# Attention heads in pairs: scores and value products on alternating halves of the TensorE array

## Chip, cores and metric

One Trainium2 chip, one core. The metric is the device time of one execution of the program, in microseconds. Before the change three runs took 1611.38, 1611.39 and 1611.91 us; the median is 1611.39.

## What is computed

A mixing block with expert retrieval, and behind it a block of two layers: layer 0 with gated linear attention, layer 1 with sparse attention, both with four heads that attend to a memory of 256 tokens, each followed by a feed-forward net. There are 256 tokens, D = 1024, all in float32. What the change touches is attention, cut here to the lines that matter:

```
MEM_HEADS = 4; MEM_HEAD_DIM = 64; MEM_LEN = 256
NSA_HEADS = 12; NSA_GROUPS = 4; NSA_HEAD_DIM = 64; SEL_BLOCK = 64; SEL_TOPK = 16; WINDOW = 512

def mem_attention(q, mem_kv):                      # in both layers
    s = jnp.einsum('bshd,bmhd->bhsm', qh, kh).astype(jnp.float32) * MEM_HEAD_DIM ** -0.5
    p = jax.nn.softmax(s, axis=-1)
    o = jnp.einsum('bhsm,bmhd->bshd', p, vh.astype(jnp.float32))

def nsa_mixer(q, gates, shared, rel_bias):         # layer 1, 12 heads
    ...
    o_c = jnp.einsum('bgrqk,bgkd->bgrqd', p_c, vc.astype(jnp.float32))   # compressed keys
    ...
    s_s = jnp.einsum('bgrqd,bgqkd->bgrqk', qb, k_sel) + group_bias(d_s)  # selected blocks
    p_s = masked_softmax(s_s, (d_s >= 0)[:, :, None])
    o_s = jnp.einsum('bgrqk,bgqkd->bgrqd', p_s, v_sel.astype(jnp.float32))
    ...
    s_w = jnp.einsum('bgrqd,bgkd->bgrqk', qb, kwb) + common_bias(d_w)    # window
    p_w = masked_softmax(s_w, mask_w)
    o_w = jnp.einsum('bgrqk,bgkd->bgrqd', p_w, vwb.astype(jnp.float32))
    o = gb[..., 0:1] * o_c + gb[..., 1:2] * o_s + gb[..., 2:3] * o_w
```

With 256 tokens there are four blocks of 64 and up to 16 are selected, so the selected part and the window part both see all earlier keys; they differ in keys, values and gate.

## The kernel before

One program holds five instruction streams, written out by hand for the engines; each waits on semaphores that the others raise. TensorE (PE) multiplies into PSUM: four banks (`bank`) used in turn by projections, and a tile `wide` of four banks for attention. ScalarE (ACT) takes exponentials and copies PSUM to SBUF; VectorE (DVE) takes maxima and scales probabilities. The order of the work is the order of the calls in each stream: nothing schedules it. Activations lie transposed, features on the partitions, 128 at a time; so two heads of 64 features share one group of 128 partitions, the first on partitions 0 to 63 and the second on 64 to 127.

A memory head J goes through five steps. `score(J)` on PE: two matmuls (128 tokens each) of 64 rows, 128 stationary and 256 moving columns, into bank J % 2 of `wide`. `maxi(J)` on DVE takes the maximum, `expo(J)` on ACT the exponential with its sum, `probs(J)` on DVE divides. `turn(J)` on PE makes four transposes into bank 2, and `turned(J)` on ACT copies them to SBUF. `values(J)` on PE: four matmuls whose stationary operand holds the 128 value columns of the head and of its neighbour, into bank 3; `summed(J)` on ACT copies the half of the partitions that belongs to the head. Heads 0 to 3 are layer 0, where the steps stand between the levels of the linear attention (`pair(level)` on PE, `decay(n)` on ACT, `decayed(n)` and `keep_pairs(level)` on DVE) and projections (`gla_v`); heads 4 to 7 are layer 1, between projections of 32 matmuls (`queries1`, `keys1`, `values1`).

The sparse heads are 24 jobs, in the order of this table:

```
NSA = [(m, base, tt) for m in range(6) for base in range(2) for tt in range(TT)]
```

m is the pair of heads that share 128 partitions, base which of the two, tt which 128 tokens. A job with tt = 0 sees 128 keys and one with tt = 1 sees 256. `nsa_score(J)` makes two matmuls of 64 rows (selected, window) into bank J % 2; `nsa_max` on DVE adds the bias, moves the scores to SBUF and takes the maximum; `nsa_exp` (ACT), `nsa_probs` (DVE), `nsa_turn` (PE), `nsa_turned` (ACT), `nsa_values` (PE, one matmul for the compressed keys and two or four more) and `nsa_summed` (ACT) follow. A score must wait until the job two before it has been read, a transpose until the copy of the one before, and the values until the results of the job before are copied. The loop on PE runs

```
for J in range(len(NSA)):
    nsa_turn(J)
    if J + 3 < len(NSA):
        nsa_score(J + 3)
    if J:
        nsa_values(J - 1)
    if J in BETWEEN:
        wout1(*BETWEEN[J])
```

where `wout1` is a quarter of one step of the output projection (four matmuls of 256 columns), put between the jobs by the table BETWEEN: 14 pieces in the loop and the last two behind it. Each matmul of the source is two MATMUL records in the profile, each with its LDWEIGHTS; a transpose is one.

Of the kernel before, what the change touches and what calls it, by code (L numbers as in the profile page):

```python
# [5 lines left out]
S = 256  # L6
D = 1024
KT = D // 128
TT = S // 128
# [122 lines left out]
def program(nc, a, out):  # L132
# [4 lines left out]
    with ctx:  # L137
# [189 lines left out]
        nP = take(2, 4, 128)  # L327
# [63 lines left out]
        NSA = [(m, base, tt) for m in range(6) for base in range(2) for tt in range(TT)]  # L391
# [266 lines left out]
        def _(act):  # L658
# [205 lines left out]
            def summed(J):  # L864
                layer, kind, h, tt = JOBS[J]
                mo = job_bufs(layer)[5]
                act.wait_ge(a_o, J + 1)
                lo = 64 * (h % 2)
                copy(mo[lo:lo + 64, h // 2, :], wide[lo:lo + 64, 3, 0:S]).then_inc(a_done, 1)
# [50 lines left out]
            turned(0)  # L920
            expo(2)
            decay(5)
            summed(0)
            turned(1)
            expo(3)
            decay(6)
            summed(1)
# [3 lines left out]
            summed(2)  # L931
            turned(3)
            summed(3)
# [115 lines left out]
            def nsa_turned(J):  # L1049
                blocks = 2 * (NSA[J][2] + 1)  # L1050
                act.wait_ge(n_t, J + 1)
                if J >= 2:
                    act.wait_ge(n_o, J - 1)
                copy(nP[:, J % 2, 0:blocks, :], wide[:, 2, 0:blocks * 128].rearrange("p (a b) -> p a b", b=128)).then_inc(n_c, 1)

            def nsa_summed(J):
                m, base, tt = NSA[J]
                lo = 64 * base
                act.wait_ge(n_o, J + 1)
                copy(naT[lo:lo + 64, m, tt * 128:tt * 128 + 128], wide[lo:lo + 64, 3, 0:128])\  # L1060
                    .then_inc(n_done, 1)

            queries1(0)
            turned(4)
            expo(6)
            queries1(1)
            summed(4)
            turned(5)
            expo(7)
            queries1(2)  # L1070
            summed(5)
# [5 lines left out]
            summed(6)  # L1077
# [4 lines left out]
            summed(7)  # L1082
# [3 lines left out]
            for J in range(len(NSA)):  # L1086
                nsa_turned(J)
                if J:
                    nsa_summed(J - 1)
                if J + 3 < len(NSA):  # L1090
                    nsa_exp(J + 3)
            nsa_summed(len(NSA) - 1)
# [10 lines left out]
        def _(dve):  # L1103
# [447 lines left out]
            maxi(2)  # L1551
            keep_pairs(3)
            decayed(4)
            maxi(3)
            probs(2)
            keep_pairs(4)
# [146 lines left out]
            maxi(6)  # L1703
# [15 lines left out]
            probs(5)  # L1719
# [959 lines left out]
```

## Time and profile before

| | |
|---|---|
| median of three runs | 1611.39 us (1611.38 to 1611.91) |
| span of the profiled execution | 1608.7 us; the profile gives no other time for it, so that 2.7 us of the median lie around the span |
| busy: PE, DVE, ACT, POOL | 1490.8, 944.0, 412.9, 597.0 us |
| granted TensorE clock, mean | 0.994 of full speed |
| layer 0's memory heads | from 887.7 to 916.2 |
| layer 1's memory heads | from 1226.1 to 1290 |
| sparse heads, first score to the end of the projection | 1287.4 to 1378.9 |

How to read it: times are counted from the start of the span. A line number is that of a helper where a helper issues the instruction (L663 is ACT's `copy`). PE is the stream of matmuls and PEld that of the weight loads, which overlap it; a matmul's record also holds the time until its result is out, so that records overlap and the distance from one to the next is shorter than a record.

### The profile page before, as it was taken

How to read it: one execution, taken by the hardware profiler on the slowest of the kernel's cores; microseconds unless marked ns; L12 is line 12 of the kernel's file. 1: busy time of each engine (PE TensorE's matmuls, PEld its weight loads, DVE VectorE, ACT ScalarE, POOL GpSimd, SP SyncE). 2: the span in 40 equal slices, each digit the busy share in tenths (PEclk: the TensorE clock that was granted, in tenths of full speed). 3: DMA queues.
4: the chain of work that ended last, by engine and by line, in shares of the span. 5: the costliest groups of instructions: out<-in, count | busy, mean ns of one | idle time of the engine just before them, and what ended most of it. 6: DMA issues, size and time to landing. Idle time of an engine off the chain costs nothing.

```text
span 1608.7 us, 22053 instructions
## 1 busy us (share of the span) xinstructions
PE 1490.8 (93%) x7680; PEld 1122.0 (70%) x7682; DVE 944.0 (59%) x2391; ACT 412.9 (26%) x1006; POOL 597.0 (37%) x525
## 2 busy tenths in 40 slices
PE   8999899989899877777799999999999999999997
PEld 7999845554445323223247788999998888899997
DVE  5652587666766776676457734555553145555554
ACT  2110223222222232222115521121123145311112
POOL 4860234334344444443333105555520000455551
PEclk9999999999999999999999999999999999999999
DMA  8464699999999999999994227444424220544431
GB/s 334 157 232 166 256 427 427 426 411 427 427 423 426 425 427 427 427 427 390 426 399 163 76 100 283 166 163 170 139 107 156 105 79 1 213 168 157 157 130 39
DMA packets 63383, 420.63 MB, mean 261 GB/s; under 512 B 7340, under 2 KB 7788, under 8 KB 16812
## 3 DMA queue, kind: packets, MB, share of 16 engines
q0 software_dynamic: 38560, 277.19, 41.5%
q1 hardware_dynamic: 24736, 142.35, 24.8%
q8 instruction: 47, 0.77, 0.2%
q14 instruction: 40, 0.33, 0.1%
HBM read 417.28 MB, written 3.45 MB: 262 GB/s over the span
## 4 chain that ended last, share of the span: by engine, by line
PE 66%; DMA 20%; issue 5%; DVE 4%; POOL 3%; ACT 2%; SPq 0%; POOLq 0%; DVEq 0%
DMA arena<-uv_dram,arena 18%; PE bank L2309 15%; PE wide L2349 9%; PE wide L2110 9%; PE bank L1841 6%; PE bank L1867 4%; PE bank L1960 2%; PE bank L1931 2%; POOL arena L503 2%; PE bank L2476 2%; PE bank L1921 2%; PE bank L2277 2%; PE bank L1818 2%; ACT arena L663 1%; PE bank L2132 1%
## 5 line engine op out<-in xcount | busy, mean ns | idle before, releaser
L2110 PE MATMUL wide<-arena 128*128 128x512 f32 x1024 | 473.0, 609 | 95.7 <-ACT arena L663 95.5
L2110 PEld LDWEIGHTS wide<-arena 128*128 128x128 f32 x1024 | 189.7, 193 | 356.5 <-issue 194.2
L1388 DVE CUSTOM_DVE_ANT_0 arena<-arena,wide 128x1024 f32<-128x1024 f32 x256 | 312.5, 1221 | 191.4 <-DMA arena<-uv_dram,arena 186.5
L503 POOL DMA_INDIRECT arena<-uv_dram,arena x256 | 259.4, 1013 | 405.3 <-PE wide L2110 287.8
L663 ACT ACTIVATE arena<-arena 128x2 f32<-128x2 f32 (+4 forms) x205 | 72.2, 354 | 532.8 <-DVE arena L1388 413.4
L1602 DVE SCALAR_TENSOR_TENSOR arena<-arena,prm 128x255 f32<-128x255 f32 (+1 forms) x152 | 126.0, 849 | 55.6 <-ACT arena L663 55.5
L2349 PE MATMUL wide<-arena,wring 128*128 128x256 f32 x704 | 158.6, 379 | 0.0
L2349 PEld LDWEIGHTS wide<-arena,wring 128*128 128x128 f32 x704 | 130.9, 190 | 16.2
L1636 DVE TENSOR_TENSOR arena<-bank,arena 128x128 f32<-128x128 f32 x266 | 73.9, 290 | 105.2 <-PE bank L2309 101.6
L514 POOL TENSOR_TENSOR arena<-arena 128x512 f32<-128x512 f32 x15 | 20.2, 1349 | 280.8 <-ACT arena L663 280.1
L663 ACT ACTIVATE arena<-bank 128x128 f32<-128x128 f32 (+8 forms) x101 | 40.4, 402 | 303.2 <-PE bank L2309 104.5
L2309 PE MATMUL bank<-arena 128*128 128x128 f32 x912 | 108.0, 275 | 0.0
L530 POOL TENSOR_TENSOR arena<-wring 128x512 f32<-128x512 f32 x38 | 48.3, 1272 | 158.0 <-PE bank L2309 153.7
L2309 PEld LDWEIGHTS bank<-arena 128*128 128x128 f32 x912 | 104.9, 192 | 0.0
L663 ACT ACTIVATE arena<-cst,arena 128x128 f32<-128x128 f32 x256 | 88.8, 394 | 41.2 <-DVE arena L1409 40.5
L1841 PE MATMUL bank<-hT,wring 128*128 128x256 f32 x384 | 84.9, 380 | 1.6 <-DVE hT L1149 1.6
L1841 PEld LDWEIGHTS bank<-hT,wring 128*128 128x128 f32 x384 | 72.3, 190 | 12.2 <-DVE hT L1149 2.4
L2309 PE MATMUL bank<-hT,wring 128*128 128x128 f32 x608 | 80.2, 275 | 0.0
L2309 PEld LDWEIGHTS bank<-hT,wring 128*128 128x128 f32 x608 | 76.9, 192 | 2.0
L663 ACT ACTIVATE arena<-arena,prm 128x256 f32<-128x256 f32 x76 | 41.5, 593 | 113.9 <-DVE arena L1636 113.9
L1818 PE MATMUL bank<-arena,wring 128*128 128x256 f32 x224 | 51.7, 391 | 7.7 <-DMA wring<-win_dram 7.7
L533 POOL TENSOR_TENSOR arena<-arena,wring 128x512 f32<-128x512 f32 x38 | 54.5, 1435 | 0.0
(288 smaller groups left out, 2118.0 us busy)
## 6 DMA issues: line engine op xcount, KB each, us to landing
wring<-ffn_dram SPq DMA_DIRECT2D x43, 1024.0 KB, 5.0
wring<-ffn_dram SPq DMA_DIRECT2D x44, 512.0 KB, 3.5
wring<-win_dram SPq DMA_DIRECT2D x15, 1024.0 KB, 5.3
wring<-wout_dram SPq DMA_DIRECT2D x12, 1024.0 KB, 4.8
wring<-wq_dram SPq DMA_DIRECT2D x5, 1024.0 KB, 7.6
wring<-mix_dram SPq DMA_DIRECT2D x4, 1024.0 KB, 5.3
arena<-uv_dram,arena POOLq DMA_INDIRECT x256, 12.0
wring<-memkv_dram SPq DMA_DIRECT2D x4, 1024.0 KB, 9.4
```

Of the source, the lines that this page charges most:

```text
L503: pool.indirect_dma_start(out=G[:, n % NBUF, :], out_offset=None, in_=a["uv"], in_offset=bass.IndirectOffsetOnAxis(ap=idx[:, u, r:r + 1], ...
L533: TT_(s2, s1, a11, ALU.subtract).then_inc(w_sums, 1)
L663: return nc.scalar.activation(o, i, func, scale=scale, **kw)
L1388: V.tensor_tensor_reduce(out=G[:, n % NBUF, 0:D], in0=G[:, n % NBUF, 0:D], in1=wide[:, 0:2, :].rearrange("p a b -> p (a b)"), scale=1.0, s ...
L1602: return V.scalar_tensor_tensor(out=fy[:, k % 2, c, sh:S], in0=src, scalar=w_, in1=fy[:, k % 2, c, sh:S], op0=ALU.mult, op1=ALU.add)
L1636: V.tensor_tensor(o, own, i, ALU.add).then_inc(joined, 1)
L1818: ins = MM(b[:, m * S:(m + 1) * S], w[:, (m * KT + k) * 128:(m * KT + k + 1) * 128], src[:, k, :], start=k == 0 and m == 0, stop=k == KT - ...
L1841: ins = MM(b[0:rows, m * S:(m + 1) * S], w[:, (m * kt + k) * width:(m * kt + k) * width + rows], src[:, k, :], start=k == 0, stop=k == kt - 1)
L1867: ins = MM(o, a_[:, q * 128:(q + 1) * 128], b_[:, q, :], start=q == 0, stop=q == 3)
L2110: ins = MM(wide[:, 2 + h, :], diag[:, n % 4, e, :], G[:, r % NBUF, D + 512 * h:D + 512 * (h + 1)], start=r % (HEADS * TOPK) == 0, stop=r % ...
L2309: ins = MM(o, a_[:, q * 128:(q + 1) * 128], b_[:, q, :], start=q == 0, stop=q == 3)
L2349: ins = MM(wide[:, m // 2, (m % 2) * S:(m % 2 + 1) * S], w[:, (16 + m) * 128:(17 + m) * 128], fh[:, k % 2, :], start=False, stop=last and ...
```

## The change

Heads are taken by pairs, the two of one group of 128 partitions. `score(J)` and `nsa_score(q)` now make the matmuls of both heads, alternating between partitions 0 to 63 and 64 to 127, each head into its own bank. `values(J)` and `nsa_values(q)` alternate too: each matmul has the 64 value columns of its head as the stationary operand and writes partitions 0 to 63 or 64 to 127 of bank 3. `summed` and `nsa_summed` copy all 128 partitions once per pair. The table NSA has its two inner loops exchanged, so that jobs 2q and 2q + 1 are a pair; nP has four buffers in place of two. The number of matmuls is the same. The streams of PE, ACT and DVE are written anew around this:

```
-        NSA = [(m, base, tt) for m in range(6) for base in range(2) for tt in range(TT)]
+        NSA = [(m, base, tt) for m in range(6) for tt in range(TT) for base in range(2)]
+        PAIRED = len(NSA) // 2
...
             def score(J):
-                if J - 2 >= (0 if layer == 0 else JOBS1.start):
-                    pe.wait_ge(a_m, J - 1)
-                    pe.wait_ge(a_e, J - 1)
+                if J % 4:
+                    pe.wait_ge(a_e, J)
                 for j in range(2):
-                    lo = 64 * (h % 2)
-                    ins = MM(wide[:, J % 2, j * S:(j + 1) * S], mq[lo:lo + 64, h // 2, j * 128:(j + 1) * 128],
-                             memk[lo:lo + 64, layer, h // 2, :], start=True, stop=True)
-                ins.then_inc(a_s, 1)
+                    for base in range(2):
+                        lo = 64 * base
+                        ins = MM(wide[:, base, j * S:(j + 1) * S], mq[lo:lo + 64, h // 2, j * 128:(j + 1) * 128],
+                                 memk[lo:lo + 64, layer, h // 2, :], start=True, stop=True)
+                        if j:
+                            ins.then_inc(a_s, 1)
...
             def values(J):
-                pe.wait_ge(a_c, J + 1)
+                pe.wait_ge(a_c, J + 2)
...
                     for k in range(TT):
-                        ins = MM(wide[:, 3, j * 128:(j + 1) * 128], memv[:, layer, k, h // 2 * 128:(h // 2 + 1) * 128],
-                                 Pt[:, J % 2, 2 * j + k, :], start=k == 0, stop=k == TT - 1)
+                        for base in range(2):
+                            lo = 64 * base
+                            v0 = h // 2 * 128 + lo
+                            ins = MM(wide[lo:lo + 64, 3, j * 128:(j + 1) * 128], memv[:, layer, k, v0:v0 + 64],
+                                     Pt[:, base, 2 * j + k, :], start=k == 0, stop=k == TT - 1)
...
             def nsa_values(q):
-                o = wide[:, 3, 0:128]
-                MM(o, vcblk[:, gp, 2 * r:2 * r + 2, :].rearrange("p b d -> p (b d)"), pcT[:, 2 * tt + gp, :], start=True, stop=False)
+                for base in range(2):
+                    MM(wide[64 * base:64 * base + 64, 3, 0:128], vcblk[:, gp, 2 * r + base, :], pcT[:, 2 * tt + gp, :],
+                       start=True, stop=False)
                 n = 0
                 for j in range(2):
                     for k in range(tt + 1):
-                        ins = MM(o, vsw[:, j, k, gp * 128:(gp + 1) * 128], nP[:, J % 2, n, :], start=False, stop=n == 2 * tt + 1)
+                        for base in range(2):
+                            lo = 64 * base
+                            ins = MM(wide[lo:lo + 64, 3, 0:128], vsw[:, j, k, gp * 128 + lo:gp * 128 + lo + 64],
+                                     nP[:, (2 * q + base) % 4, n, :], start=False, stop=n == 2 * tt + 1)
...
-            for J in range(len(NSA)):
-                nsa_turn(J)
-                if J + 3 < len(NSA):
-                    nsa_score(J + 3)
-                if J:
-                    nsa_values(J - 1)
-                if J in BETWEEN:
-                    wout1(*BETWEEN[J])
+            BETWEEN = {0: [(0, 0), (0, 1)], 1: [(1, 0), (1, 1)], 3: [(2, 0)], 4: [(2, 1)], 5: [(3, 0)], 6: [(3, 1)],
+                       7: [(4, 0)], 8: [(4, 1)], 9: [(5, 0), (5, 1)], 10: [(6, 0)], 11: [(6, 1)]}
+            for q in range(PAIRED):
+                nsa_turn(2 * q)
+                if q:
+                    nsa_values(q - 1)
+                nsa_turn(2 * q + 1)
+                if q + 2 < PAIRED:
+                    nsa_score(q + 2)
+                for n, half in BETWEEN.get(q, ()):
+                    wout1(n, half)
```

What moves, first on PE in the sparse loop. Before, one job after the other: transposes (L2436), a score (L2422), the values (L2451, L2455), a piece of the projection (L2476); one row is one matmul of the source, or several alike.

```order
L2436 MATMUL wide<-cst,arena 128x128 [waits nsa_probsT,nsa_probs]
L2436 MATMUL wide<-cst,arena 128x128
L2422 MATMUL wide<-arena 128x256 [waits nsa_max]
L2422 MATMUL wide<-arena 128x256
L2451 MATMUL wide<-arena 128x128 [waits nsa_out,nsa_probsT]
L2455 MATMUL wide<-arena 128x128 x4
L2476 MATMUL bank0<-arena,wring 128x256 [waits w_full2,freed_by_act]
L2476 MATMUL bank0<-arena,wring 128x256
L2476 MATMUL bank1<-arena,wring 128x256 [waits w_full3,freed_by_act]
L2476 MATMUL bank1<-arena,wring 128x256
```

In the changed program, the second transposes and the score of the third turn, which has no piece of the projection, and then the fourth turn up to its score (L2443 transposes, L2428 scores, L2459 and L2466 values):

```order
L2443 MATMUL wide<-cst,arena 128x128 [waits nsa_probsT,nsa_probs]
L2443 MATMUL wide<-cst,arena 128x128
L2428 MATMUL wide<-arena 128x128 [waits nsa_max]
L2428 MATMUL wide<-arena 128x128 x3
L2443 MATMUL wide<-cst,arena 128x128 [waits nsa_probsT,nsa_probs]
L2443 MATMUL wide<-cst,arena 128x128 x3
L2459 MATMUL wide<-arena 64x128 [waits nsa_out,nsa_probsT]
L2459 MATMUL wide<-arena 64x128
L2466 MATMUL wide<-arena 64x128 x4
L2443 MATMUL wide<-cst,arena 128x128 [waits nsa_probsT,nsa_probs]
L2443 MATMUL wide<-cst,arena 128x128 x3
L2428 MATMUL wide<-arena 128x256 [waits nsa_max]
```

Between two scores there are now two sets of transposes and the values of the pair before; the values stand ahead of the score, and each score row is a pair.

On ACT, at the entry of the sparse loop, before (L1046 exponentials, L663 copies; "nsa_turned" marks the copy of transposes):

```order
L663 ACTIVATE arena<-bank0 90x512 [waits group_full]
L663 ACTIVATE arena<-bank1 128x512 [waits group_full]
L1046 ACTIVATE arena<-arena 128x128 [waits nsa_max]
L1046 ACTIVATE arena<-arena 128x128
L663 ACTIVATE arena<-wide 128x256 [waits nsa_turned]
L1046 ACTIVATE arena<-arena 128x256 [waits nsa_max]
L1046 ACTIVATE arena<-arena 128x256
L663 ACTIVATE arena<-wide 128x512 [waits nsa_turned]
```

and now (L1045 and L664):

```order
L664 ACTIVATE arena<-bank0 90x512 [waits group_full]
L664 ACTIVATE arena<-bank1 128x512 [waits group_full]
L1045 ACTIVATE arena<-arena 128x256 [waits nsa_max]
L1045 ACTIVATE arena<-arena 128x256
L1045 ACTIVATE arena<-arena 128x256 [waits nsa_max]
L1045 ACTIVATE arena<-arena 128x256
L664 ACTIVATE arena<-wide 128x256 [waits nsa_turned] x2
L1045 ACTIVATE arena<-arena 128x128 [waits nsa_max]
```

Two exponentials of 256 keys stand ahead of the first copy, where one of 128 keys stood.

On PE in layer 0, from the transposes of head 0, before (L2200 transposes, L2187 scores, L2148 levels, L2212 values):

```order
L2200 MATMUL wide<-cst,arena 128x128 [waits att_probs]
L2200 MATMUL wide<-cst,arena 128x128 x3
L2187 MATMUL wide<-memk,arena 128x256 [waits att_exp,att_max]
L2187 MATMUL wide<-memk,arena 128x256
L2148 MATMUL bank0<-arena 128x128 [waits freed_by_dve,gla_decayed]
L2148 MATMUL bank0<-arena 128x128 x3
L2148 MATMUL bank1<-arena 128x128 [waits freed_by_dve]
L2148 MATMUL bank1<-arena 128x128 x3
L2212 MATMUL wide<-arena,memv 128x128 [waits att_probsT]
```

and now (L2204, L2190, L2150):

```order
L2204 MATMUL wide<-cst,arena 128x128 [waits att_probs]
L2204 MATMUL wide<-cst,arena 128x128 x3
L2150 MATMUL bank0<-arena 128x128 [waits freed_by_dve,gla_decayed]
L2150 MATMUL bank0<-arena 128x128 x3
L2150 MATMUL bank1<-arena 128x128 [waits freed_by_dve]
L2150 MATMUL bank1<-arena 128x128 x3
L2204 MATMUL wide<-cst,arena 128x128 [waits att_probsT,att_probs]
L2204 MATMUL wide<-cst,arena 128x128 x3
L2190 MATMUL wide<-memk,arena 128x256 [waits att_exp]
L2190 MATMUL wide<-memk,arena 128x256 x3
```

The transposes of head 1 wait for the copy of those of head 0 with only one level between them; the scores of heads 2 and 3 follow as one block.

## Rows read from the trace of the kernel before

**Rows 1.** The page: busy time, share of the span and instructions of each engine.
```profile
PE 1490.8 (93%) x7680; PEld 1122.0 (70%) x7682; DVE 944.0 (59%) x2391; ACT 412.9 (26%) x1006; POOL 597.0 (37%) x525
```
**Rows 2.** Busy time by stretches: stretch, length, engines (instructions), PE clock, DMA share, GB/s.
```profile
890.00:900.00 10.00, 10.00 (x54) 7.27 (x53) 9.86 (x18) 5.29 (x15) 3.19 (x2) 1.00 0.32 104
900.00:910.00 10.00, 10.00 (x55) 7.27 (x54) 9.86 (x16) 6.43 (x14) 2.55 (x2) 1.00 0.03 12
...
920.00:930.00 10.00, 10.00 (x58) 8.74 (x57) 2.17 (x3) 1.77 (x2) 0.00 (x0) 1.00 0.32 107
...
1298.00:1310.00 12.00, 11.55 (x68) 9.30 (x68) 6.97 (x42) 6.03 (x23) 0.00 (x0) 1.00 0.48 176
1310.00:1322.00 12.00, 12.00 (x70) 9.80 (x69) 4.88 (x27) 4.92 (x18) 0.00 (x0) 1.00 0.00 1
```
**Rows 3.** Chain that ended last, sparse loop: start, length on the chain, work.
```profile
1319.97 1.06 PE wide L2422 x4
1321.03 0.42 PE wide L2451 x2
1321.45 0.89 PE wide L2455 x8
...
1324.28 1.73 PE bank L2476 x8
```
**Rows 4.** The same chain, mean squares of layer 0: 128 rows, then 64 rows.
```profile
943.17 0.43 PE bank L2174 x2
943.60 0.63 PE bank L2175 x2
```
**Rows 5.** Timeline of PE: scores of heads 0 and 1, then of head 2.
```profile
887.73 1.14 PE L2187 MATMUL wide<-memk,arena 64*128 64x256 f32 x8
...
896.38 1.13 PE L2187 MATMUL wide<-memk,arena 64*128 64x256 f32 x4
```
**Rows 6.** Groups by line and shape, 1297 to 1378: records of the value products.
```profile
L2455 PE MATMUL wide<-arena 128*128 128x128 f32 x144 | 20.0, 274 | 0.0
...
L2451 PE MATMUL wide<-arena 90*128 90x128 f32 x48 | 11.5, 320 | 0.0
```
**Rows 7.** Timeline of PE: matmuls with 16 stationary columns.
```profile
812.75 1.92 PE L2053 MATMUL bank<-arena,wring 128*16 128x128 f32 x16
```
**Rows 8.** Timeline, sparse loop: copies, weight loads, one maximum (two windows), one exponential.
```profile
1320.01 0.38 ACT L663 ACTIVATE arena<-wide 128x256 f32<-128x256 f32 x1 [0.91 <-PE wide L2436]
...
1321.07 0.42 DVE L1746 CUSTOM_DVE_ANT_0 arena<-wide,arena 128x256 f32<-128x256 f32 x1 [2.23 <-PE wide L2422]
1321.17 0.97 PEld L2455 LDWEIGHTS wide<-arena 128*128 128x128 f32 x8
...
1321.42 0.42 DVE L1746 CUSTOM_DVE_ANT_0 arena<-wide,arena 128x256 f32<-128x256 f32 x1
...
1322.55 0.50 ACT L1046 ACTIVATE arena<-arena 128x256 f32<-128x256 f32 x1
...
1323.53 0.58 ACT L663 ACTIVATE arena<-wide 128x512 f32<-128x512 f32 x1
```
**Rows 9.** Chain that ended last, entry of the sparse loop: a maximum and exponential of 128 keys.
```profile
1298.08 0.52 DVE arena L1746 x4
1298.63 0.88 ACT arena L1046 x4
```
**Rows 10.** Timelines of PE and ACT, layer 0: transposes; decay; copy of the transposes.
```profile
895.86 0.60 PE L2200 MATMUL wide<-cst,arena 128*128 128x128 f32 x4
...
896.44 2.13 ACT L663 ACTIVATE arena<-arena 96x1024 f32<-96x1024 f32 x2
898.48 0.57 ACT L663 ACTIVATE arena<-wide 128x512 f32<-128x512 f32 x1
```
**Rows 11.** Timeline of PE, layer 1: matmuls with 64 moving columns, and the next work.
```profile
1243.57 0.49 PE L2488 MATMUL bank<-prm,arena 128*90 128x64 f32 x4
1243.90 7.13 PE L1841 MATMUL bank<-arena,wring 128*128 128x256 f32 x32
```

More of the change, by code:

```diff
@@ L326, in program @@
         nE = take(4, 2, S)
-        nP = take(2, 4, 128)
+        nP = take(4, 4, 128)
         xgE = gap
@@ L920, in _ @@
             turned(0)
+            turned(1)
+            decay(5)
             expo(2)
-            decay(5)
+            expo(3)
             summed(0)
-            turned(1)
-            expo(3)
             decay(6)
-            summed(1)
             keep_v(2)
@@ L930, in _ @@
             decay(7)
-            summed(2)
             turned(3)
-            summed(3)
+            summed(1)
             keep_v(3)
@@ L1702, in _ @@
             probs(4)
-            maxi(6)
+            probs(5)
             b = full("cmp_out")
@@ L1718, in _ @@
             ins.then_inc(c_v, 1)
-            probs(5)
+            maxi(6)
             maxi(7)
@@ L1770, in _ @@
             nsa_probs(0)
+            nsa_probs(1)
             nsa_max(2)
-            for J in range(len(NSA)):
-                if J + 1 < len(NSA):
-                    nsa_probs(J + 1)
-                if J + 3 < len(NSA):
-                    nsa_max(J + 3)
+            nsa_max(3)
+            for q in range(PAIRED):
+                if q + 1 < PAIRED:
+                    nsa_probs(2 * q + 2)
+                    nsa_probs(2 * q + 3)
+                if q + 2 < PAIRED:
+                    nsa_max(2 * q + 4)
+                    nsa_max(2 * q + 5)
             add_groups("wout1", xgF, P("norm_ffn", 8, 8))
@@ L2236, in _ @@
             score(0)
-            score(1)
             pair(2)
@@ L2240, in _ @@
             turn(0)
+            pair(3)
+            turn(1)
             score(2)
-            pair(3)
+            pair(4)
             values(0)
-            turn(1)
-            score(3)
-            pair(4)
-            values(1)
             gla_v(2)
@@ L2250, in _ @@
             pair(5)
-            values(2)
             turn(3)
             pair(6)
-            values(3)
             gla_v(3)
+            values(2)
             pair(7)
@@ L2386, in _ @@
             score(4)
-            score(5)
             pe.wait_ge(late, LATE)
@@ L2482, in _ @@
             turn(4)
-            score(6)
             b = begin("cmp_out")
@@ L2489, in _ @@
             done(ins)
+            turn(5)
+            score(6)
             queries1(1)
             values(4)
-            turn(5)
-            score(7)
             queries1(2)
-            values(5)
             turn(6)
@@ L2509, in _ @@
             keys1(1)
-            values(6)
             turn(7)
@@ L2514, in _ @@
             nsa_score(0)
-            nsa_score(1)
-            values(7)
+            values(6)
             b = begin("cmp_pT")
```

105 lines of the change are left out of this document (52 added, 53 removed).

## The prediction

> **What bounds the kernel now.** I read the page first: TensorE (PE) is busy for 93% of the span, VectorE (DVE) 59%, ScalarE (ACT) 26% [rows 1]. A mean over stages decides nothing, so the second view is busy time by stretches, over the two places that the change touches. In the layer-0 mixer (890 to 930) and in the loop of the sparse heads (from 1310) PE is busy for the whole of each stretch; DVE is near full from 890 to 910, and is busy for under half of the time in the loop [rows 2]. The third view is the chain that ended last: through the loop it never leaves PE [rows 3]. So PE's time there is the kernel's time, as long as the other engines keep the pace.
>
> Rows 3 also give PE's prices. Every source matmul is two records; one record of 128 moving columns takes 0.111 us of the chain (0.89 / 8), one of 256 takes 0.216 (1.73 / 8). The scores, which use 64 rows, take more: four records of 256 should be 0.86 and are 1.06, and the two value records behind them should be 0.22 and are 0.42. Each change of shape between 128 and 64 rows thus costs about 0.19; the mean squares of layer 0, which alternate the two shapes, show the same (0.43 becomes 0.63) [rows 4].
>
> **Scores by pairs.** The trace has this case already. The first two memory heads of layer 0 are scored one behind the other, on opposite halves of the rows: eight records take 1.14 us, and four records of one head elsewhere 1.13 [rows 5]. The second head is free, even with a head's records in one run instead of alternating. I therefore price a pair as one head. One block costs its records plus two changes: 0.86 + 0.38 = 1.25 for 256 keys, 0.44 + 0.38 = 0.83 for 128. Twelve blocks of each become six: 6 x 1.25 + 6 x 0.83 = 12.5, less 0.4 because two of the old blocks stood side by side and shared a change: **-12.1**. In the memory heads three blocks per layer become two (the first two heads overlapped before): 2 x 1.25 = **-2.5**.
>
> **Values by pairs.** A head's value products ran with 128 stationary columns, half of them for the other head and never copied. Now each has 64 columns and writes its own half of the output partitions; the number of records stays: 144 + 48 in the sparse loop [rows 6] and 64 for the eight memory heads (four matmuls each), 256 in all, 28.4 us at 0.111. No row of this trace shows two column halves at once. The bounds: no overlap leaves 0.111 per record, since a narrow stationary alone buys nothing (16 records of 128 moving columns take 1.92 us with only 16 stationary columns; less the 0.27 of a record's length that is again 0.110 from one to the next) [rows 7]; full overlap, as the row halves show, gives 0.056, or 14.2 us in all. I take full overlap, the nearest row being rows 5. New are the changes of shape: 16 blocks stand between 128-column work. No row has this change with 64 columns; I take 0.19 a side from rows 4, 0.38 x 16 = 6.1, with zero and twice that as ends. Sum: 14.2 + 6.1 - 28.4 = **-8.1** (without overlap +6.1). The Trainium skill (TensorE: Matmul & The Clock Gate, Measured speedup vs the span model) gives 2.38 times for three column tiles; two halves at that efficiency would be an estimated 0.070 per record, and the sum an estimated 1598. No run here shows it yet.
>
> **Waits that the new order makes.** Both scores of a pair use the two score banks, so both maxima must be read before the next pair; and ACT now does two exponentials ahead of the next copy.
> - Entry of the sparse loop. ACT has the third and fourth exponentials, now both of 256 keys, ahead of its first copy, and PE has only the first transposes to do meanwhile. From the end of the score: 0.2 to the first maximum, 0.77 for it (two windows of 0.42 that overlap by 0.07), two exponentials of 0.98 each (from 1322.55 to the copy at 1323.53; the second maximum hides under the first of them), 0.38 for the copy of 256 columns, 0.2 for hand-offs: 3.5 us [rows 8]. PE covers 0.4 (shape change, two transposes). Wait about 3.1. Before, the same place had one exponential of 0.88 and 0.45 of PE's idle time [rows 2, 9].
> - The third turn of the loop has no piece of the output projection. The next transposes need the copy behind two 128-key exponentials: 0.2 + 0.52 + 2 x 0.88 + 0.58 + 0.2 = 3.3 [rows 8, 9], against three shape changes, four transposes and a value block on PE, 0.57 + 0.44 + 0.67 = 1.7: about 1.5.
> - Elsewhere a turn with a score of 128 keys has transposes 0.44, values 1.11 + 0.38, score 0.83 and a projection piece of 1.73, 4.5 us of PE work, and one with 256 keys 0.89 + 0.67 + 0.38 + 1.25 + 1.73 = 4.9. Against that stands the loop from a score over maxima, exponentials, copy and transposes to the next score: 3.5 + 0.22 + 0.19 + 0.44 = 4.4 and 3.3 + 0.44 + 0.19 + 0.86 = 4.8. Hidden, but barely. Net for the sparse heads: 3.1 + 1.5 - 0.45 = **+4.1**.
> - Layer 0. The transposes of head 1 now stand where the score of head 2 stood, behind one pair of levels. Their bank is freed by a copy behind ACT's 2.13 us of decay: it ends at 899.05, and PE would be ready at 895.86 + 0.44 + 1.79 = 898.2 [rows 10]. Wait **+1.0**. DVE, full until 910, does the same work as before and has idle time from there on (2.17 us busy of the ten from 920) [rows 2], so I don't let it take over.
> - Layer 1's memory heads have a projection of 6.9 us between almost all steps: **+0.1** for one copy.
>
> Half of ACT's result copies go; they are not on the chain and count nothing. Larger buffers cost nothing; no transfer moves. What follows, two feed-forwards and a projection, is bound by PE as well, and keeps what is won.
>
> **Sum.** -12.1 - 2.5 - 8.1 + 4.1 + 1.1 = -17.5. The profiled span is 1608.7; the median of the runs is 1611.4, some 2.7 of which lie around the span and stay. Forecast 1611.4 - 17.5 = **1593.9**. Its own range is 1591 to 1598: cheaper column changes give at most 2 us, since the loop above then binds; a loop or shape change a little dearer costs up to 4.
>
> **Rivals.**
> 1. Column halves overlap in part. The fastest pace of a load with its matmul that the trace shows for work of 128 rows is four records of 64 moving columns from 1243.57 to the next work at 1243.90, so 0.082 each [rows 11]. If issue is that slow: 256 x 0.026 = 6.8 lost, 0.3 fewer waits: **1600**. Those loads had 90 columns, which speaks against it.
> 2. Column halves don't overlap: +14.2, with 0.7 fewer waits: **1607**. For: no row shows it. Against: row halves do, in this number format. This is 0.25% faster, near the edge of what a measurement of this kernel can tell from no change, 0.2% (3.2 us).
> 3. Slower: the loads of the column halves can't hide. Today a load overlaps the stream before it: eight loads of 128 columns take 0.97 us, in step with matmuls 0.111 apart, on the same rows of the array [rows 3, 8]. If 64-column loads, half of 0.111, stood in line with a stream of 0.111, a record would be 0.166: 256 x 0.11 = 28.3 lost, 1.3 fewer waits: **1621**. The point from which it decides is 0.125 per record, where the gain is gone. The Trainium skill (the same page, What overlaps and what doesn't) says that a load overlaps a running matmul only on another group of rows, which would make this the outcome for column halves. The 128-row work of rows 8 contradicts it.
> 4. The change doesn't do what it says: neither half overlaps once heads alternate. Scores return to their old price, +14.6 on rival 2: 1622. Rows 5 speak against it.
> 5. ACT and DVE's loop binds: 0.3 us more in each of ten turns, 1597, inside the forecast's range.
>
> **Chances.** Full overlap 0.62 (rival 5 within it), rival 1 0.15, rival 2 0.12, rivals 3 and 4 0.08, something that cancels 0.03. Faster by over 0.2%: 0.62 + 0.15 + two thirds of rival 2 = 0.85; within 0.2%: the other third and the rest, 0.07; slower 0.08. The range 1590.5 to 1608 takes in the forecast, rival 1 and most of rival 2, and leaves out the slower cases and the edges.
>
> **What would show it.** Right: eight score records of a pair in 1.1 us; sixteen 64-column records of a memory pair in 0.9 us plus a gap near 0.2 on either side; one PE wait of 3 us before the second transposes of the sparse loop, one of 1.5 in its fourth turn, one of 1 near 900; the stretch from the first sparse score to the last projection shorter by some 14. Wrong: records of the value products that start 0.11 apart or more, or ACT's exponentials releasing PE in every turn.

## The result and the profile after

The changed kernel took **1600.99 us** (median of 8 runs, 1593.09 to 1605.29), the kernel before 1612.1 beside it: a ratio of 0.9908 (95% interval 0.9885 to 0.9932). That is faster by 0.9%. It is inside the stated range of 1590.5 to 1608, 7 us above the forecast of 1593.9, and outside the 1591 to 1598 that the prediction gave full overlap alone. The eight runs fall in two groups, three at 1593.1 to 1593.8, where the forecast lies, and five at 1599.1 to 1605.3; the profiled one took 1602.9 (span 1601.1) and belongs to the upper group. The page's busy line answers to [rows 1]:

```profile
PE 1483.6 (93%) x7680; PEld 1110.1 (69%) x7682; DVE 941.0 (59%) x2391; ACT 407.0 (25%) x990; POOL 596.6 (37%) x525
```

PE has the same number of instructions and is busy for 7.2 us less. The chain that ended last, in the sparse loop, answers to [rows 3] (start, length on the chain, work):

```profile
1315.27 1.06 PE wide L2428 x8
...
1319.99 0.22 PE wide L2443 x2
1320.20 0.37 PE wide L2459 x4
1320.57 0.88 PE wide L2466 x16
1321.46 0.37 PE wide L2443 x2
1321.83 0.69 PE wide L2428 x8
```

The x of a row counts records, two for each matmul of the source. Sixteen value records (L2466) take 0.88, so 0.055 each where eight took 0.89: the two column halves overlap fully. The change of shape is in the 0.37 of L2459, whose four records should take 0.22: 0.15. The eight score records of two heads (the first L2428, 256 keys) take 1.06, which is what four took. In the timeline of PE (start, length, instruction, idle time before it and what ended it) the score of a pair in layer 0 answers to [rows 5], the values of a pair stand below it, and then the three waits that were forecast:

```profile
899.29 0.63 PE L2204 MATMUL wide<-cst,arena 128*128 128x128 f32 x4 [0.96 <-ACT arena L664]
899.85 1.14 PE L2190 MATMUL wide<-memk,arena 64*128 64x256 f32 x8
...
902.90 1.09 PE L2220 MATMUL wide<-arena,memv 128*64 128x128 f32 x16
...
1307.15 0.62 PE L2443 MATMUL wide<-cst,arena 128*128 128x128 f32 x2 [2.96 <-DVE arena L1762]
...
1325.32 0.63 PE L2443 MATMUL wide<-cst,arena 128*128 128x128 f32 x4 [1.45 <-ACT arena L664]
```

They are 0.96, 2.96 and 1.45 us, against 1.0, 3.1 and 1.5 in the prediction. What ended the 2.96 is DVE's work on the probabilities here (L1762), and ACT's copy, which the prediction names, in the second profile below; the wait is the same. From the first sparse score (1293.53) to the first work behind the output projection (1371.21) it takes 77.7 us, where it took 91.5 (1287.40 to 1378.90): 13.8 less, as forecast. So all that was forecast is there, and yet this execution is 9 us longer than forecast. The view by stretches shows where (columns as in [rows 2]; the eighth number is PE's granted clock, 1.00 being 2.4 GHz and 0.50 being 1.2):

```profile
1220.00:1224.00 4.00, 4.00 (x33) 3.82 (x31) 0.00 (x0) 1.88 (x2) 0.00 (x0) 1.00 1.08 227
1224.00:1226.00 2.00, 2.00 (x16) 1.85 (x17) 0.63 (x4) 0.93 (x2) 0.00 (x0) 0.82 0.90 285
1226.00:1228.00 2.00, 1.90 (x10) 1.21 (x8) 1.24 (x2) 1.09 (x4) 0.00 (x0) 0.50 1.00 397
1228.00:1244.00 16.00, 16.00 (x68) 15.32 (x68) 1.93 (x10) 3.62 (x12) 0.00 (x0) 0.50 0.09 36
1244.00:1246.00 2.00, 2.00 (x7) 1.58 (x6) 0.00 (x0) 0.00 (x0) 0.00 (x0) 0.56 0.00 0
1246.00:1250.00 4.00, 4.00 (x20) 3.54 (x19) 0.00 (x0) 0.00 (x0) 0.00 (x0) 1.00 0.00 0
...
1308.00:1310.00 2.00, 2.00 (x11) 1.60 (x10) 1.05 (x9) 0.69 (x4) 0.00 (x0) 0.50 0.69 291
```

In layer 1 the granted clock is halved from about 1225 to 1245. PE had not been idle before: it was at work on 32 matmul records with only 36 moving columns (L2386). A second, short stretch of 0.50 lies behind the wait of 2.96 us. The profiled execution of the kernel before has 1.00 in all of 1205 to 1295, with the same narrow records (1222.49 to 1226.08) and as much DMA traffic:

```profile
1220.00:1225.00 5.00, 5.00 (x37) 4.69 (x35) 0.00 (x0) 1.88 (x2) 0.00 (x0) 1.00 1.05 239
1225.00:1230.00 5.00, 5.00 (x43) 4.59 (x43) 1.92 (x6) 3.44 (x10) 0.00 (x0) 1.00 0.96 354
```

So the narrow records, with that traffic beside them, do not bring the clock down every time.

### The profile page after: what moved, and what is told of

The parts are those of the page before. It is cut to its first block, busy times and chain, and to the rows that moved or that the text cites. A ratio compares the mean times of both kernels' runs of the same rounds, so it can differ in the third digit from the quotient of the medians.

```text
span 1601.1 us, 22015 instructions
## 1 busy us (share of the span) xinstructions
PE 1483.6 (93%) x7680; PEld 1110.1 (69%) x7682; DVE 941.0 (59%) x2391; ACT 407.0 (25%) x990; POOL 596.6 (37%) x525
## 4 chain that ended last, share of the span: by engine, by line
PE 67%; DMA 20%; issue 5%; DVE 4%; ACT 2%; POOL 2%; POOLq 0%; DVEq 0%; SPq 0%
DMA arena<-uv_dram,arena 19%; PE bank L2313 15%; PE wide L2353 9%; PE wide L2112 9%; PE bank L1843 7%; PE bank L1869 5%; PE bank L1962 3%; PE bank L1820 3%; PE bank L2488 2%; ACT arena L664 2%; PE bank L1923 2%; POOL arena L504 2%; PE bank L2281 2%; PE bank L1933 2%; PE bank L2134 1%
## 5 line engine op out<-in xcount | busy, mean ns | idle before, releaser
L2112 PE MATMUL wide<-arena 128*128 128x512 f32 x1024 | 478.2, 615 | 90.2 <-ACT arena L664 89.9
L1386 DVE CUSTOM_DVE_ANT_0 arena<-arena,wide 128x1024 f32<-128x1024 f32 x256 | 312.4, 1220 | 190.4 <-DMA arena<-uv_dram,arena 185.4
L664 ACT ACTIVATE arena<-arena 128x2 f32<-128x2 f32 (+4 forms) x205 | 72.2, 354 | 537.5 <-DVE arena L1386 416.9
L664 ACT ACTIVATE arena<-bank 128x128 f32<-128x128 f32 (+8 forms) x101 | 40.3, 401 | 294.7 <-PE bank L2313 104.5
L664 ACT ACTIVATE arena<-cst,arena 128x128 f32<-128x128 f32 x256 | 88.8, 394 | 41.2 <-DVE arena L1407 40.5
L664 ACT ACTIVATE arena<-arena,prm 128x256 f32<-128x256 f32 x76 | 41.5, 593 | 113.8 <-DVE arena L1634 113.8
```

Source lines behind the costliest of these rows:

```text
L664: return nc.scalar.activation(o, i, func, scale=scale, **kw)
L1386: V.tensor_tensor_reduce(out=G[:, n % NBUF, 0:D], in0=G[:, n % NBUF, 0:D], in1=wide[:, 0:2, :].rearrange("p a b -> p (a b)"), scale=1.0, s ...
L2112: ins = MM(wide[:, 2 + h, :], diag[:, n % 4, e, :], G[:, r % NBUF, D + 512 * h:D + 512 * (h + 1)], start=r % (HEADS * TOPK) == 0, stop=r % ...
```

## The experiments

Two questions were open. Does the pairing do what the sum says, and by what (theory A: column halves overlap when the heads alternate)? And what is the half clock: a cost of the pairs, or of something else in that stage?

**The same kernel again.** No edit.

> The changed kernel, unaltered. Theory A (the columns' pairing does all that was forecast, and what separates the runs is a stretch of half clock in layer 1 that falls in some executions): the times lie in two groups, one at 1593 to 1594, one at 1599 to 1605, with nothing in between but two or three single runs; a profile with no half clock between 1215 and 1260 us belongs to the lower group, one with a granted clock of 0.50 over 5 to 20 us there to the upper, and the sum of PE's time outside that stretch is the same in both. Theory B (the matmul pairs themselves run at two speeds from run to run): the 16-record value blocks of the memory heads, 1.09 us in the profile at hand, would be 1.3 us or more in a profile of the upper group. Median expected by A: 1599 to 1603.

Measured: 1593.51 us (six runs: five at 1592.8 to 1594.5, one at 1604.1), ratio 0.9878 (0.9847 to 0.9909). The profiled execution, span 1591.0, is of the lower group, and its clock is 1.00 from 1205 to 1285. The median that was expected, 1599 to 1603, did not come: the same program had five of eight runs in the upper group first and one of six now, so its median is 1600.99 or 1593.51 by the draw. Timeline of PE in that stage, in the first profile of the changed kernel:

```profile
1221.36 3.66 PE L2386 MATMUL bank<-wring,arena 128*128 128x36 f32 x32
1224.94 1.79 PE L2190 MATMUL wide<-memk,arena 64*128 64x256 f32 x8
1226.84 13.89 PE L2398 MATMUL bank<-arena 128*128 128x68 f32 x64
```

and in this one, of the same program:

```profile
1220.56 3.66 PE L2386 MATMUL bank<-wring,arena 128*128 128x36 f32 x32
1224.15 1.14 PE L2190 MATMUL wide<-memk,arena 64*128 64x256 f32 x8
1225.46 7.79 PE L2398 MATMUL bank<-arena 128*128 128x68 f32 x64 [0.17 <-issue]
```

The same 64 records take 13.89 us in the one and 7.79 in the other. The two spans differ by 10.1 us; 0.8 of it is there before the 36 columns start, and the other 9.3 arise from there to the end of the next projection (1250.07 and 1239.99), which is what the half clock costs. The value blocks of memory pairs are 1.09 in both, so the pairs do not run at two speeds.

**128 stationary columns again, in the order of the pairs.**

```
-  ins = MM(wide[lo:lo + 64, 3, j * 128:(j + 1) * 128], memv[:, layer, k, v0:v0 + 64],
+  ins = MM(wide[:, 3, o:o + 128], memv[:, layer, k, h // 2 * 128:(h // 2 + 1) * 128],
...
```

The sparse values likewise, with ACT's two half copies instead of one.

> The changed kernel, but each value product has 128 stationary columns again, as before the change, and writes its own 128 columns of bank 3; nothing of the result changes. Theory (column halves run at once, one record per 0.056 us plus a shape change of 0.19 on either side of a block): the 256 value records go back to 0.111 us each, 28.4 us, without shape changes, so that this kernel is 7 to 8 us slower than the changed kernel with equal clock: 1600 to 1601, where the changed kernel's runs without clock loss took 1593. A block of a memory pair takes 16 x 0.111 = 1.78 us in place of 1.09. Rival (the halves give nothing, the gain is that of the scores and of the new order alone): no difference, 1593 without clock loss. Loss of clock in layer 1 can add up to 12 us in some runs under both.

Measured: 1605.9 us (seven runs; four at 1604.2 to 1605.9, three at 1611.7 to 1615.2), ratio 0.9966 (0.9938 to 0.9994). Its lower group is some 11 us above that of the changed kernel, where 7 to 8 were expected. Its memory values:

```profile
902.43 1.95 PE L2221 MATMUL wide<-arena,memv 128*128 128x128 f32 x16
```

1.95 where the changed kernel has 1.09 (from the start to the next work 1.79 and 1.02; 1.78 was expected). Against the second profile of the changed kernel the span is 12.1 us longer (1603.1 and 1591.0). Of these, 9.4 are the value blocks, by the prices in the table below; 1.2 are clock, since behind the wait of 2.96 us, which this kernel has too, the half clock lasted longer here (16 projection records 5.90 us; 4.73 in that profile, 3.72 undisturbed); and 0.4 lie ahead of the first memory score (887.46 and 887.03). The last 1.1 were not traced.

**No alternation inside a block.** The loop over the two heads is the outer one; nothing else moves.

```
-  for j in range(2):
-      for k in range(TT):
-          for base in range(2):
+  for base in range(2):
+      for j in range(2):
+          for k in range(TT):
```

> The changed kernel with the alternation taken out: in every score and value block first all matmuls of the first head, then all of the second, on the same halves. Theory A (halves overlap whatever the order within a block, as the eight records of heads 0 and 1 did before the change): the same records per block and the same time, 1593 in runs without clock loss. Rival (alternation is needed): a block takes its records one after the other; values add up to 14 us, scores up to 14 us, 1607 to 1621. On the clock: if the alternating score of layer 1's first pair is what sets off the loss of clock at 1225, the loss is gone from all runs here; if it comes from the narrow matmuls around it, which stand in every version, some runs are still 6 to 12 us longer.

Measured: 1602.38 us (eight runs; six at 1600.5 to 1603.2, two at 1612), ratio 0.9943 (0.9916 to 0.997): 8 us above the lower group of the changed kernel. Timeline of PE:

```profile
899.12 1.14 PE L2190 MATMUL wide<-memk,arena 64*128 64x256 f32 x8
...
902.17 1.58 PE L2220 MATMUL wide<-arena,memv 128*64 128x128 f32 x16
...
1305.82 0.43 PE L2460 MATMUL wide<-arena 90*64 90x128 f32 x2
1306.09 0.27 PE L2465 MATMUL wide<-arena 128*64 128x128 f32 x1
1306.09 0.32 PE L2460 MATMUL wide<-arena 90*64 90x128 f32 x1
...
1312.43 0.43 PE L2460 MATMUL wide<-arena 90*64 90x128 f32 x2
1312.70 0.71 PE L2465 MATMUL wide<-arena 128*64 128x128 f32 x5
1313.14 0.32 PE L2460 MATMUL wide<-arena 90*64 90x128 f32 x1
1313.25 0.27 PE L2465 MATMUL wide<-arena 128*64 128x128 f32 x1
1313.31 0.27 PE L2460 MATMUL wide<-arena 90*64 90x128 f32 x1
1313.36 1.10 PE L2465 MATMUL wide<-arena 128*64 128x128 f32 x10
```

The scores don't need the alternation (four records a head, 1.14 as before). The value blocks do: 1.58 instead of 1.09 for eight records a head. With ten a head the second head's first record (L2460 x1 at 1313.14) starts only 0.71 us after the first head's, behind seven of its records; from there on the two overlap, and then the rest of the second runs alone. With six a head it starts 0.27 after the first, behind three. In both, three records of the first half are still to come. So in these blocks the second half starts late enough to leave only that many, and with four records a head, as in the scores, that is so from the first record on. Why was not tried, nor whether row halves and column halves differ in it. Together the blocks account for the loss: 4 memory blocks 0.49 longer each, 6 blocks of twelve records 0.23 and 6 of twenty 0.71 make 7.6, and the spans differ by 7.7 (1598.7 and 1591.0). The two runs at 1612 show that a second group does not need the alternating scores.

**Filling the waits.** Two pieces of the output projection go between the first and second transposes of the loop, one moves to a later turn, and on ACT the first copy of layer 0 stands ahead of the fifth decay.

```
-  BETWEEN = {0: [(0, 0), (0, 1)], 1: [(1, 0), (1, 1)], 3: [(2, 0)], ...
+  BETWEEN = {1: [(1, 0)], 2: [(1, 1)], 3: [(2, 0)], ...
...
+                else:
+                    wout1(0, 0)
+                    wout1(0, 1)
```

> The changed kernel with its three waits covered: two pieces of the output projection stand between the first and the second transposes of the sparse loop, one piece moves from the second turn to the third, and ACT copies the transposes of head 0 before its fifth decay. Theory: the waits of 2.96, 1.45 and 0.96 us go, and with the first of them the 3.5 us of half clock behind it, 1.3 us more: 1586 to 1588 in runs without loss of clock in layer 1. Rival (ACT and DVE bind the loop, and the wait reappears in later turns): 1591 to 1593. Loss of clock in layer 1 should be as frequent as in the changed kernel if these waits have nothing to do with it, and gone if they set it off.

Measured: 1593.86 us (three runs at 1589.2 to 1591.3, three at 1596.4 to 1597.8), ratio 0.9874 (0.9846 to 0.9903). PE's waits from 880 to 1372 (line, what it waits for: total, times, longest), first of the changed kernel, then of this one:

```profile
PE wide L2443 <- DVE arena L1762: 3.0, 1, 3.0
PE wide L2443 <- ACT arena L664: 1.4, 1, 1.4
PE wide L2204 <- ACT arena L664: 1.3, 2, 1.0
```

```profile
PE wide L2443 <- ACT arena L664: 1.4, 1, 1.4
PE bank L2488 <- DMA wring<-wout_dram: 0.9, 1, 0.9
...
PE wide L2204 <- ACT arena L664: 0.3, 1, 0.3
```

The waits of 2.96 and 0.96 were real costs, and the half clock behind the first is gone with it. The 1.45 moved to the turn that now has no piece, and the piece fetched earlier waits 0.9 for its weights, which is part of why the lower group lies some 3 us above the expected 1586 to 1588. The two groups, 6 to 7 us apart, are still there. And the profile, of a run of the lower group, has a half clock of its own, in a place where the changed kernel had none. It lies behind 24 records of 30 moving columns in turn with 8 of 90, again without a gap (the second row shows the granted clock of 0.50 just behind them):

```profile
1269.04 8.84 PE L1843 MATMUL bank<-hT,wring 128*128 128x256 f32 x32
```

```profile
1270.00:1272.00 2.00, 2.00 (x6) 1.65 (x5) 1.75 (x7) 0.51 (x1) 0.00 (x0) 0.50 0.00 0
```

This projection takes 7.15 in both profiles of the changed kernel, so 1.7 are lost.

**Narrow matmuls in turn with wide ones.** Edits to layer 1 alone, on the changed kernel: matmuls of 36 and 68 moving columns are issued in turn with those of 256 columns from the neighbouring projection. The core of it:

```
+  for m in range(2):
+      for k in range(KT):
+          last = MM(bq[:, m * S:(m + 1) * S], wq_[:, (m * KT + k) * 128:(m * KT + k) * 128 + 128], xn1[:, k, :], ...
+          ins = MM(bg[:, m * 36:(m + 1) * 36], xn1[:, k, m * 128:(m + 1) * 128], wg[:, k * 36:(k + 1) * 36], ...
```

> The changed kernel with the narrow matmuls of layer 1 (36 and 68 moving columns, 32 and 64 records) spread between those of 256 columns: the gate projection between that of the memory queries, the compression between that of the first queries; the score of heads 4 and 5 stands in the middle. The work is the same. Theory (PE loses half of its clock at 1225 because of the long run of narrow matmuls): the granted clock stays at full in the whole stretch from 1200 to 1260 and all runs lie together at 1593 to 1596. Rival (the loss has nothing to do with the narrow matmuls): runs still spread over 6 to 12 us, and the half clock is seen again in about the same place.

Measured: 1598.43 us (1595.91 to 1600.67, without clear groups), ratio 0.9896 (0.9872 to 0.992), above the 1593 to 1596 that were expected. In the profile the long loss is gone, but the new order put other work late, half clock followed a wait of 1.76 us of its own, and the records of 30 columns, still in one run, have half clock behind them as in the kernel with the filled waits. A better order (hidden layer and queries exchanged on ACT and DVE, the matmuls of 30 columns in turn with the keys' projection as well) was then run on both kernels.

> The changed kernel with the second edit alone: in layer 1 the matmuls with 36, 68 and 30 moving columns are issued in turn with matmuls of 256 columns. Theory A (half clock behind narrow matmuls makes the upper group): one group of runs at 1592.5 to 1594.5, the waits of 2.96 and 1.45 us and the 3.5 us of half clock behind the first of them still there; granted clock 1.00 from 1215 to 1285 us. Rival (chance, not the matmuls' width): 1593 in a third to half of the runs, 1599 to 1605 in the rest.

Measured: 1593.77 us (six runs, 1590.88 to 1594.52), ratio 0.9862 (0.9838 to 0.9887); clock 1.00 from 1205 to 1295.

> The kernel before with the second edit alone (narrow matmuls of layer 1 issued in turn with matmuls of 256 columns); the scores and values are those of before. Theory A (the half clock belongs to the narrow stage, which both kernels have, and not to the pairs): the runs of before at 1616 to 1620, 8 of the 24 so far, have no counterpart here, all runs lie at 1609 to 1612, and the median hardly moves, 1610.5. Rival (it comes by chance with PE's load): a third of the runs stays at 1616 to 1620. If all of the new runs were clearly under 1609, the narrow stage would cost something in the undisturbed runs too.

Measured: 1610.54 us (twelve runs, 1609.55 to 1611.2), ratio 0.9975 (0.996 to 0.999). The kernel before, beside it, had 7 of 16 runs at 1616.8 to 1620.0. The loss belongs to the narrow stage that both kernels have; the pairs don't cause it. No run of the kernel before from its upper group was profiled, so for that kernel the place of the loss is shown by this edit alone.

**Which narrow stage.** First only the 36 columns in turn (the edit quoted above and nothing else); then the better order with the 36 columns in one run again.

> The changed kernel, with only the 32 matmuls of 36 moving columns issued in turn with the 16 of 256 columns of the group ahead; the 64 of 68 columns stand in one run as before. Theory A1 (the run of 36 columns is what the clock falls behind: in the profile with the loss it falls at 1225.5, one us before the first matmul of 68 columns): all runs at 1592.5 to 1594.5. Theory A2 (the 68 columns matter, or both together): some 4 in 10 runs stay at 1597 to 1605, as in the changed kernel.

Measured: 1593.56 us (five runs: 1593.3 to 1593.6 three times, 1595.0, 1596.4), ratio 0.9873 (0.9846 to 0.99).

> The kernel with the narrow matmuls in turn, less one piece: the 32 matmuls of 36 moving columns stand in one run again, those of 68 and 30 columns are in turn with matmuls of 256. Theory A1 (the run of 36 columns alone does it): two groups again, 1593 and 1596 to 1605; the loss may be shorter than in the changed kernel, 3 to 8 us instead of 10, if the wide matmuls behind bring the clock back sooner. Theory A2 (the 68 columns matter): one group at 1592.5 to 1594.5.

Measured: 1596.81 us (two runs at 1594.1 and 1594.6, four at 1596.0 to 1598.4), ratio 0.9888 (0.9863 to 0.9913). Stretches of the profiled execution (span 1594.2), first of the kernel with the 36 columns in turn, then of the one with the 36 columns in one run and the others in turn:

```profile
1225.00:1230.00 5.00, 4.46 (x35) 3.89 (x35) 1.82 (x6) 4.06 (x7) 0.00 (x0) 1.00 0.55 210
1230.00:1235.00 5.00, 5.00 (x44) 5.00 (x43) 0.00 (x0) 1.26 (x6) 0.00 (x0) 1.00 0.51 213
```

```profile
1225.00:1230.00 5.00, 4.43 (x21) 4.13 (x21) 0.64 (x4) 1.51 (x2) 0.00 (x0) 0.54 0.90 318
1230.00:1235.00 5.00, 5.00 (x27) 4.49 (x27) 0.00 (x0) 0.00 (x0) 0.00 (x0) 0.78 0.13 56
```

With the 36 columns in one run the clock fell before the run's end, at about 1225.4 (the run takes 4.09 us here, 3.66 elsewhere), so neither the 68 columns nor the score behind it are needed. What stands behind the run goes with how long the clock stays down (some 7 us with wide matmuls in between, 20 with 68 columns in one run). With the 36 columns in turn and the 68 in one run, no run shows the loss. Two of its five runs lie above the expected 1594.5: the one at 1595.0 is the profiled one, 1.8 us late at the first memory score (888.81; 887.03 in the second profile of the changed kernel) and at 1.00 in all of 1190 to 1295; the one at 1596.4 has a mean granted clock of 0.992, as its fastest have. The four upper runs of the other kernel have 0.984 to 0.987. Over all runs:

| kernels | runs | in the upper group |
|---|---|---|
| 36 columns in one run: before, after (twice), wide, blocked, filled | 86 | 34 |
| the same, wide matmuls among what follows | 6 | 4 |
| 36 columns in turn with 256 (without the first trial, which has waits of its own) | 28 | none (the 1596.4 is not counted, its clock being 0.992) |

For the kernel before that is 20 of 51 runs, for the changed one 6 of 14.

**All together.** The better order, with the waits filled: two pieces between the transposes, exactly one in every turn.

```
+  BETWEEN = {0: [(0, 1)], 1: [(1, 1)], 2: [(2, 0)], 3: [(2, 1)], 4: [(3, 0)], ... 11: [(6, 1)]}
...
+                else:
+                    wout1(0, 0)
+                    wout1(1, 0)
```

> The changed kernel with two edits. First, two pieces of the output projection (8 matmuls of 256 columns each) stand between the first and the second transposes of the sparse loop and one in each of its 12 turns, and ACT's first copy of the loop stands ahead of its decay copies. Second, in layer 1 the matmuls with 36, 68 and 30 moving columns are issued in turn with matmuls of 256 columns out of the neighbouring groups. Theory A (half clock behind narrow runs and behind the 2.96 us wait is all that keeps runs above 1593): the waits of 2.96 and 1.45 us before transposes shrink to under 0.9 us together and the one of 0.96 us in layer 0 goes, -4.4 us; the half clock of 3.5 us behind the entry goes, -1.3; no run has half clock between 1215 and 1285 us; 1586.4 (1585 to 1589) in every run. Rival (the clock falls by chance, whatever the matmuls in that stretch are): two groups of runs, 1587 and 1593 to 1597, as often as in the changed kernel. Rival (what is filled in front of the loop comes back at its end, where the projection has then run out): 1590 to 1592 in every run, with new waits of 2 to 4 us behind the last turns.

Measured: **1585.56 us** (five runs, 1584.67 to 1585.96), ratio 0.9813 (0.9787 to 0.984): 26 us under the kernel before's usual 1611.5, and the narrowest spread of all these kernels. Stretches over the entry of the loop, and the only wait of the memory heads or the loop that is left:

```profile
1298.00:1302.00 4.00, 4.00 (x33) 3.19 (x32) 2.59 (x18) 2.95 (x11) 0.00 (x0) 1.00 0.17 68
1302.00:1306.00 4.00, 4.00 (x37) 3.07 (x34) 2.76 (x15) 2.51 (x10) 0.00 (x0) 1.00 0.00 0
```

```profile
PE bank L2497 <- ACT arena L664: 0.4, 1, 0.4
```

PE is busy throughout at full clock. Against the kernel with the better order alone it gains 8.2: the three waits are 5.4 (2.96 + 1.45 + 0.96), the half clock behind the first of them 1.6 (16 projection records 4.93 instead of 3.72, the score before them 1.13 instead of 0.71). Of the other 1.2, 0.7 lie ahead of the first memory score (888.74 and 888.07); the rest was not traced.

## Why the prediction was right, and where it was not

Taken against the profile of the second set of runs (span 1591.0), which has no long stretch of half clock, step by step:

| step | predicted | measured | from |
|---|---|---|---|
| scores by pairs | -14.6 | -14.5 | 1.06 and 0.65 on the chain, 0.19 for the change of shape behind; 1.14 in layer 0 |
| values by pairs | -8.1 | -9.4 | 0.055 a record; a block's two changes 0.31 (0.15 + 0.16), not 0.38: 19.0 instead of 28.4 |
| sparse waits | +4.1 | +4.0 | 2.96 + 1.45 - 0.45 |
| layers 0 and 1 | +1.1 | +1.3 | 0.96 and 0.34 |
| clock behind the entry wait | 0 | +1.5 | chain: score 1.16 for 0.65, 16 projection records 4.66 for 3.65 |
| sum | -17.5 | -17.1 | span 1608.7 to 1591.0: -17.7, of which 0.7 lie ahead of the first memory score (887.73 and 887.03) |

- **Scores.** [Rows 5] carried over exactly. That the order doesn't matter there is shown too: 1.14 without alternation.
- **Values.** Full overlap was an analogy from the row halves, and it held. Rival 1 (0.082 a record, 1600 us) and rival 2 are excluded by the records, although the median, 1600.99, is what rival 1 gives. The time alone would have picked the wrong mechanism. That the median lies inside the stated range is luck in that sense: the range reached to 1608 for rivals that did not come, and what moved the median was none of them. The Trainium skill (TensorE: Matmul & The Clock Gate, What overlaps and what doesn't) lets a load overlap a matmul only on another group of rows; the trace disagrees: both column halves use all 128 rows, each record has its own load (16 in 0.85 us in a memory pair), and a record takes 0.055.
- **Waits.** Each is where it was put, within 0.25 us. ACT and DVE bind in no other turn, so rival 5 did not come. Two sums behind them are off by 0.1 without changing the outcome: 895.86 + 0.44 + 1.79 is 898.1, and 3.3 less 1.7 is 1.6.
- **What failed** is a term that the sum does not have: it takes PE's clock for constant. It comes nearest to saying so of the work behind the loop, which "is bound by PE as well, and keeps what is won"; the narrow stage of layer 1, between the two places that change, is not mentioned. All prices came from stretches at 1.00, and the median of three runs that stood beside them came from undisturbed runs as well. In 20 of 51 runs the kernel before is 5 to 9 us slower, and the changed kernel 5 to 12 in 6 of 14; the profile of one of these six puts the loss behind the 36 columns, and with those in turn it is gone from both kernels. Five of the first eight runs were such, and they set the median. No rival had this, and no term of the sum had the half clock behind a wait of 3 us, which the prediction itself made: 1.5 us.
- **What lies around the span** is 1.8 us, not 2.7: every run's time is 1.8 above its own span. The profiled execution of the kernel before was thus some 0.9 faster than the median. The forecast starts from the median, so it does not move.
- Without the narrow stage's loss the comparison is 1610.54 against 1593.77, both with the better order: 16.8 us, against a forecast of 17.5.

What stays open: why one execution loses the clock behind the 36 columns and the next does not, whether the DMA traffic of that stage has a part in it (from 1220 to 1225 its share was 1.02 and 1.03 in the two profiles that lost the clock there, 0.99 to 1.05 in five that did not, and 0.48 to 0.86 in the four with the 36 columns in turn), and whether the loss is more frequent or longer in the changed kernel than before (6 of 14 and 20 of 51 can't tell).

## What to carry to other kernels

Matmuls that use half the rows or half the columns are worth pairing on opposite halves, alternating from one to the next, in blocks long enough to pay the change of shape at either end. When a pair holds back the next step, look for work that depends on neither (here two pieces of a projection) and put it into that gap, since the wait costs itself and the clock behind it. Before a median is read as a mechanism, look at the runs one by one and at the granted clock of each stretch. A run of narrow matmuls is worth issuing in turn with wide ones, if that makes no wait: here it took the slow group away from both kernels.

## What the runs showed of the hardware that was not expected

- The granted clock can fall while PE is busy. Behind 32 records of 36 moving columns, with PE busy for all of the 4 us ahead, it fell to 1.2 GHz and stayed there for some 20 us without a wait of PE longer than 0.2 us, in some executions and not in others of the same program. With these records in turn with others of 256 columns no run of 28 was in an upper group, and the profiled execution of each of the four kernels has 1.00 there. A shorter fall, of some 3 us, is behind the records of 30 columns in two profiles (filled waits, first trial). The Trainium skill (TensorE: Matmul & The Clock Gate, HAM oscillation — how this bites in real kernels) speaks of PE's idle gaps alone. The fall behind the narrow run, without a gap, does not fit that. The half clock behind the wait of 2.96 us does follow a gap (seven of the eight profiles that have this wait show it; the one with only the 36 columns in one run doesn't).
- Column halves reach 0.055 us a record, twice the pace of full-width work, but in full only in alternation: in blocks of six, eight or ten records a head the second half started late, and with eight 1.09 us became 1.58.
- The change between 128 and 64 columns costs 0.15 to 0.16 us a side, between 128 and 64 rows 0.19.
